# A short-conv decoder layer on eight cores: weight splits leave GpSimd, a new order for the first phase, and six units multiplied unsplit

## The chip, the cores and the metric

One Trainium2 chip, eight cores, one program on all of them with different tokens. The metric is the device time in microseconds of the slowest core, from one execution to the next; smaller is better. A profile is of one execution; times in it count from the first instruction of a core.

## What is computed

One layer (DEPTH is 1, mixer kind 0), cut from the reference to what runs:

```python
cond = jax.nn.silu(c)
mod = cond @ ada_w[i] + ada_b[i]
sh1, sc1, gt1, sh2, sc2, gt2 = [m[:, None, :] for m in jnp.split(mod, 6, axis=-1)]
h = rmsnorm(x, ln_mix_g[i]) * (1.0 + sc1) + sh1
b_gate, c_gate, xh = jnp.split(h @ sc_in, 3, axis=-1)
x = x + gt1 * ((b_gate * causal_dwconv(c_gate * xh, sc_conv)) @ sc_out)
h = rmsnorm(x, ln_ffn_g[i]) * (1.0 + sc2) + sh2
u, g = jnp.split(h @ ffn_up, 2, axis=-1)
x = x + gt2 * ((jax.nn.silu(causal_dwconv(u, ffn_conv)) * g) @ ffn_down)
```

Sizes: 2048 tokens, D 1024, F 2816, three taps, float32 in and out. cond is one row of 1024; ada_w is 1024 x 6144.

## The kernel before

**Tiling.** Each core has 256 tokens of its own and recomputes the tokens ahead of them that the two convolutions need: 260 columns for h of the first half (N1), 258 for the second (N2). Everything lies transposed, features on the 128 partitions and tokens along the row, so D is 8 chunks (NK) and F is 22 (NF). Every core reads all weights: 98 units of 128 x 1024 floats (512 KB), each eight 128 x 128 tiles. Units 0 to 23 are the mixer's input product (sc_in), 24 to 31 its output (U_OUT), 32 to 75 up (U_UP; even outputs are u, odd ones the gate g), 76 to 97 down (U_DOWN). ada_w comes in 48 blocks of 512 KB, (kind, chunk): first scale and shift of the first half by turns (blocks 0 to 15), then its gate and the second half's.

**Two-term products.** TensorE multiplies rounded floats (float32r). A weight unit is split: ScalarE copies it rounded to w_hi (L416), and VectorE (L609) or GpSimd (L380) makes w_lo = raw - w_hi; split_owner(n) says which of them. Activations are split likewise. `product` (L807) is then three matmuls per 128 x 128 tile, hi x hi (L811), lo x hi (L814), hi x lo (L815). w_hi and w_lo have 6 buffers, raw 7, ada 8.

**adaLN.** `add_up` (L530, instruction L535) multiplies one ada block by cond and sums along the row: one column of `mod`. `make_scale` (L547, L552) and `make_shift` (L538, L543 and L544, the second for the masked halo) turn columns into scale, shift and halo_shift, all on VectorE. `scale_h` (L581, L590) makes x * scale * rstd, `make_h_hi` on ScalarE (L429 and L430, halo and own columns apart) adds the shift and rounds, `make_h_lo` (L594, L602 twice) subtracts.

**The first phase.** Units 0 to 7 are laid chunk by chunk: unit k has the tiles of chunk k for outputs 0 to 7, so TensorE can begin as soon as chunk 0 of h is there, with eight open sums in the eight PSUM banks. Per chunk it needs ada blocks 2k and 2k+1, unit k and h of chunk k. Units 8 to 23 hold one output each, all eight chunks. rstd comes from a sum of squares on TensorE (L823), a mean on VectorE (L578), a power on GpSimd (L386), and a spread by TensorE (L836).

**The middle.** Every three mixer outputs give c, x and b of a chunk k: `copy_c` on ScalarE, `make_m` on VectorE (L615), the taps (ScalarE L445, VectorE L623 and L626), times b (L630), rounding on ScalarE (L449), y_lo (L634). Mixer-out begins with two open outputs, since the last y is late; `add_mixer` (L641) makes the new x, `square` its squares (L409), `make_v_hi` and `make_v_lo` (L454, L647) the unnormalised input v of the first six up outputs, which are rescaled by rstd later (`rescale`). Units 32 to 35 are again laid by chunks (two chunks, four outputs each). From output 6 on, up reads h_hi and h_lo.

**Order.** There is no planner at run time: the order on each engine is written out as a loop over steps s, one per unit. mixer_step, mixer_out_step, up_step say in which step the work of an output falls; splits_at(s) gives the units that are split in step s (two ahead in the first phase, four or five after it); ada_step(j) gives the step of an ada block: two per step in 0 to 7, one per step in 10 to 33, then one in every four. The engines wait for one another by counting semaphores. All loads are issued by SP in one queue: a load of unit n waits until w_lo of unit n-7 is made, a load of ada block j until block j-8 is summed; whatever is behind such a wait in the queue waits too. In the first phase the queue is c, x in four parts, cols (all small vectors), and then per chunk unit k, ada 2k, ada 2k+1.

h_hi, h_lo have rows of 260 floats; y_hi, y_lo (258) and v_hi, v_lo (260) lie in mid_hi, mid_lo, whose own rows for down are of 256.

## Time and profile before

| | us |
|---|---|
| median of 2 runs | 374.37 (372.99 to 375.75) |
| the profiled execution | 374.63 |
| its span, slowest core (core 4) | 373.0 |
| its span, fastest core (core 1) | 364.3 |
| TensorE busy on core 4 | 323.6 (87%) |
| VectorE busy | 283.7 (76%) |
| ScalarE busy | 156.2 (42%) |
| GpSimd busy | 83.5 (22%) |
| DMA, mean over the span | 212 GB/s, 79.2 MB |

How to read it: busy time is the time in which an engine had an instruction in work, waits for a port or a partner inside the instruction included. TensorE's matmuls overlap; what one costs in a stream is the distance between the starts of two. The granted clock is a share of 2.4 GHz. Numbers such as L609 are lines of the kernel.

### The profile page before, as it was taken

To read this page: it belongs to the slowest core of one execution; us is meant where nothing else is said; L and a number is where in the kernel's file an instruction comes from. 1 tells how busy PE (TensorE), PEld (TensorE's weight loads), DVE (VectorE), ACT (ScalarE), POOL (GpSimd) and SP (SyncE) were. 2 spreads that over 40 slices of the span, in tenths; PEclk is the share of its full clock that TensorE was granted. 3 is DMA by queue.
4 is the path that set the end of the run, shared out by engine and by line. 5 is a ranking of instruction groups with operands and counts; after the bars stand their busy time and mean duration, and the time that the engine had idled before them with its cause. 6 is when DMAs were issued, how large, how long until landed. Compare 5 with 4: busy or idle time off the path is not lost.

```text
span 373.0 us, 7028 instructions; the slowest of 8 cores (364.3 to 373.0 us)
## 1 busy us (share of the span) xinstructions
PE 323.6 (87%) x2426; PEld 317.8 (85%) x2426; DVE 283.7 (76%) x444; ACT 156.2 (42%) x250; POOL 83.5 (22%) x41
## 2 busy tenths in 40 slices
PE   4366674976999577988999999999999999999996
PEld 1256574976999577988999999999999999999996
DVE  1799997379999999999896999757877776554430
ACT  3231314451442423335365865553645546343300
POOL 0424343844355434653410000000000000000000
PEclk9997889798888768885788888888999999999999
DMA  7999987783999898733336477754777566755200
GB/s 175 322 336 333 336 256 195 204 278 124 285 335 326 285 280 268 245 112 115 118 119 217 166 235 248 256 171 134 261 245 221 211 174 189 261 171 166 77 14 30
DMA packets 22933, 79.20 MB, mean 212 GB/s; under 512 B 2545, under 2 KB 3697, under 8 KB 22898
## 3 DMA queue, kind: packets, MB, share of 16 engines
q1 hardware_dynamic: 22898, 78.75, 66.1%
q8 instruction: 20, 0.33, 0.3%
q14 instruction: 15, 0.12, 0.1%
HBM read 77.69 MB, written 1.05 MB: 211 GB/s over the span
## 4 chain that ended last, share of the span: by engine, by line
PE 65%; DVE 17%; issue 12%; DMA 2%; ACT 2%; SPq 1%; DVEq 1%; ACTq 0%
PE ps L811 22%; PE ps L814 21%; PE ps L815 21%; DVE ada L535 7%; DMA ada<-ada_t 2%; DVE w_lo L609 2%; DVE work L626 2%; DVE scale L552 1%; DVE h_lo L602 1%; ACT h_hi L430 1%; DVE shift L543 1%; DVE work L623 1%; DVE halo_shift L544 1%; DVE x L641 1%; SPq L337 0%
## 5 line engine op out<-in xcount | busy, mean ns | idle before, releaser
L811 PE MATMUL ps<-h_hi,w_hi 128*128 128x258 f32 (+2 forms) x496 | 151.0, 305 | 24.7 <-DVE h_lo L602 19.3
L814 PE MATMUL ps<-h_lo,w_hi 128*128 128x258 f32 (+2 forms) x496 | 149.8, 302 | 0.0
L815 PE MATMUL ps<-h_hi,w_lo 128*128 128x258 f32 (+2 forms) x496 | 149.7, 302 | 0.0
L811 PEld LDWEIGHTS ps<-h_hi,w_hi 128*128 128x128 f32 x496 | 105.7, 213 | 26.6 <-issue 26.6
L416 ACT ACTIVATE w_hi<-raw 128x1024 fp32r<-128x1024 f32 x98 | 101.9, 1050 | 29.2 <-PE ps L811 28.5
L814 PEld LDWEIGHTS ps<-h_lo,w_hi 128*128 128x128 f32 x496 | 105.8, 213 | 0.0
L815 PEld LDWEIGHTS ps<-h_hi,w_lo 128*128 128x128 f32 x496 | 105.7, 213 | 0.0
L380 POOL TENSOR_TENSOR w_lo<-raw,w_hi 128x1024 fp32r<-128x1024 f32 x31 | 79.0, 2553 | 87.2 <-ACT w_hi L416 87.2
L811 PE MATMUL ps<-mid_hi,w_hi 128*128 128x256 f32 (+2 forms) x288 | 85.7, 298 | 8.1 <-DVE mid_lo L634 6.7
L609 DVE TENSOR_TENSOR w_lo<-raw,w_hi 128x1024 fp32r<-128x1024 f32 x67 | 84.4, 1272 | 0.3 <-ACT w_hi L416 0.3
L814 PE MATMUL ps<-mid_lo,w_hi 128*128 128x256 f32 (+2 forms) x288 | 84.4, 293 | 0.0
L815 PE MATMUL ps<-mid_hi,w_lo 128*128 128x256 f32 (+2 forms) x288 | 84.4, 293 | 0.0
L811 PEld LDWEIGHTS ps<-mid_hi,w_hi 128*128 128x128 f32 x288 | 59.3, 206 | 8.8 <-issue 8.8
L535 DVE SCALAR_TENSOR_TENSOR ada<-ada,cond 128x1024 f32<-128x1024 f32 x48 | 64.8, 1349 | 0.1
L814 PEld LDWEIGHTS ps<-mid_lo,w_hi 128*128 128x128 f32 x288 | 59.5, 206 | 0.0
L815 PEld LDWEIGHTS ps<-mid_hi,w_lo 128*128 128x128 f32 x288 | 59.3, 206 | 0.0
L711 DVE SCALAR_TENSOR_TENSOR work<-ps,gate,x 128x256 f32<-128x256 f32 x8 | 3.9, 483 | 34.0 <-PE ps L815 34.0
L429 ACT ACTIVATE h_hi<-h,halo_shift 128x4 fp32r<-128x4 f32 (+1 forms) x16 | 4.7, 294 | 47.6 <-DVE halo_shift L544 38.3
L474 ACT ACTIVATE work<-ps,cols_sb 128x256 f32<-128x256 f32 x19 | 8.9, 469 | 35.4 <-PE ps L815 35.4
L685 DVE SCALAR_TENSOR_TENSOR work<-ps,cols_sb,work 128x256 f32<-128x256 f32 x19 | 9.1, 481 | 18.6 <-ACT work L474 18.6
L590 DVE SCALAR_TENSOR_TENSOR h<-x,scale,rstd 128x260 f32<-128x260 f32 (+1 forms) x14 | 19.3, 1378 | 2.7 <-DVE scale L552 1.6
L823 PEld LDWEIGHTS ps<-ones,sq 128*86 128x86 f32 (+1 forms) x56 | 6.6, 195 | 10.3 <-issue 10.3
(61 smaller groups left out, 201.5 us busy)
## 6 DMA issues: line engine op xcount, KB each, us to landing
raw<-weights SPq DMA_DIRECT2D x98, 512.0 KB, 5.4
ada<-ada_t SPq DMA_DIRECT2D x48, 512.0 KB, 9.9
x<-x_t SPq DMA_DIRECT2D x4, 260.0 KB, 4.9
out_t<-work SPq DMA_DIRECT2D x8, 128.0 KB, 3.0
cols_sb<-cols SPq DMA_DIRECT2D x1, 77.5 KB, 6.3
c_row_sb<-c_row SPq DMA_DIRECT2D x1, 4.0 KB
```

Of the source, the lines that this page charges most:

```text
L380: pool.tensor_tensor(w_lo[:, n % SPLIT, :], raw[:, n % RAW, :], w_hi[:, n % SPLIT, :].bitcast(F32), ALU.subtract).then_inc(w_lo_made["POOL ...
L416: act.activation(w_hi[:, n % SPLIT, :], raw[:, n % RAW, :], ACT.Copy).then_inc(w_hi_made, 1)
L474: act.activation(z(f), u[:, HALO:N2], ACT.Copy, scale=cols[:, tap:tap + 1]).then_inc(u_tapped, 1)
L535: dve.scalar_tensor_tensor(out=block_of, in0=block_of, scalar=1.0, in1=cond[:], op0=ALU.mult, op1=ALU.mult, accum_out=mod_sum[:, v * NK + ...
L590: dve.scalar_tensor_tensor(out=h[:, i % H_RING, 0:n], in0=x[:, k, tokens_of(stage)], scalar=scale[:, stage, k:k + 1], in1=ps[:, RSTD, 0:n] ...
L609: dve.tensor_tensor(w_lo[:, n % SPLIT, :], raw[:, n % RAW, :], w_hi[:, n % SPLIT, :].bitcast(F32), ALU.subtract).then_inc(w_lo_made["DVE"], 1)
L626: dve.scalar_tensor_tensor(out=y(k), in0=m(k)[:, 0:N2], scalar=tap(0), in1=y(k), op0=ALU.mult, op1=ALU.add).then_inc(conv_tap0, 1)
L685: dve.scalar_tensor_tensor(out=z(f), in0=u[:, 1:1 + OWN], scalar=tap(1), in1=z(f), op0=ALU.mult, op1=ALU.add).then_inc(u_tap1, 1)
L811: first = pe.matmul(out_cols, hi, v_hi, start=start, stop=False)
L814: pe.matmul(out_cols, hi, v_lo, start=False, stop=False)
L815: op = pe.matmul(out_cols, lo, v_hi, start=False, stop=stop)
L823: op = pe.matmul(ps[0:size, SUMS + g, 0:1], sq[:, slot, g * size:(g + 1) * size], ones[:, 0:1], start=first, stop=last)
```

## The change

1. GpSimd splits nothing. VectorE makes every w_lo; on GpSimd only the constants and the two powers are left.
2. Six units are never split (RAW_UNITS: 6, 7, 8, 17, 20, 22, all of the mixer's input product): TensorE multiplies raw weights by float32 h, one float32 matmul per tile in place of three. For it h of the first half stays whole in eight buffers (h_in). A load into the buffer of such a unit waits for TensorE (w_used) in place of w_lo_made.
3. First phase: VectorE makes xr = x * rstd one chunk ahead; ScalarE makes scale, shift and h = xr * scale + shift (make_first_h), then rounds it; h_lo is one operation. The halo is masked later, in copy_c. Splits are made one chunk after another (split(k) in chunk k). scale and shift of the second half, and the rounding of v's shift columns, go to ScalarE too.
4. SP's queue: c, x in two parts, then per chunk ada 2k, ada 2k+1, unit k; cols behind ada 1.
5. TensorE gets 14, 9 and 8 matmuls of ones by ones (128 float32 columns) around the sum of squares and the spread.
6. Step 8 has an order written by hand on ScalarE and VectorE; y_lo of chunk 2 and later is made in its own step; mixer-out begins with three open outputs (OPEN), its steps are one earlier; the last sums of squares and the spread of rstd stand inside the first two v units.
7. Rows of h, y and v are 320 floats long, the core's own 256 tokens in elements 64 to 319, halo and v's shift columns just ahead of them.

```diff
+LINE = 64
+H_ROW = 2 * HALO - (2 * HALO) % LINE + LINE + OWN
+H_AT = H_ROW - N1
+RAW_UNITS = (NK - 2, NK - 1, NK, 17, 20, 22)
+SPLIT_UNITS = [n for n in range(UNITS) if n not in RAW_UNITS]
+OPEN = 3
 def mixer_out_step(d):
-    return U_OUT + max(1, d) + 1
+    return U_OUT + max(OPEN - 1, d)
 def split_until(s):
     if s < TILES:
-        return s + 2 + (s == TILES - 1)
+        return NK + 1
     return min(UNITS, s + 4 + (s > TILES))
-def split_owner(n):
...
             def load_weights(n):
                 if n >= RAW:
-                    sp.wait_ge(w_lo_made[split_owner(n - RAW)], split_count(n - RAW))
+                    if n - RAW in RAW_UNITS:
+                        sp.wait_ge(w_used, n - RAW + 1)
+                    else:
+                        sp.wait_ge(w_lo_made, splits_to(n - RAW))
...
-            for k in range(NK - 1):
-                load_weights(k)
+            for k in range(NK):
                 load_ada(2 * k)
                 load_ada(2 * k + 1)
-            load_ada(2 * NK - 2)
-            load_weights(NK - 1)
-            load_ada(2 * NK - 1)
+                if k == 0:
+                    sp.dma_start(cols[:], cols_in).then_inc(const_loaded, 16)
+                load_weights(k)
...
+            def make_first_h(k):
+                act.wait_ge(xr_made, k + 1)
+                act.wait_ge(shift_made, k + 1)
+                act.activation(h_in(k), h_in(k), ACT.Identity, scale=scale[:, 0, k:k + 1], bias=shift[:, 0, k:k + 1]
+                               ).then_inc(h_made, 1)
...
+            split(0)
+            act.wait_ge(bias_made, 1)
+            for k in range(NK):
+                make_scale(0, k)
+                if k > 0 and k not in RAW_UNITS:
+                    split(k)
+                make_shift(0, k)
+                if k == 0:
+                    copy_rstd(0)
+                make_first_h(k)
+                make_first_h_hi(k)
...
             dve.wait_ge(cond_made, 1)
             for k in range(NK):
                 add_up(2 * k)
-                if k > 0:
-                    make_h_lo(0, k - 1)
-                make_scale(0, k)
-                scale_h(0, k)
                 add_up(2 * k + 1)
-                make_shift(0, k)
-            make_h_lo(0, NK - 1)
+                if k == 0:
+                    split(0)
+                    make_xr(0)
+                if k + 1 < NK:
+                    make_xr(k + 1)
+                if k > 0 and k not in RAW_UNITS:
+                    split(k)
+                if k not in RAW_UNITS:
+                    make_first_h_lo(k)
+            make_first_h_lo(NK - 2)
...
+                if s == TILES:
+                    make_m(0)
+                    make_first_h_lo(NK - 1)
+                    make_y(0)
+                    make_m(1)
+                    split(NK + 1)
+                    make_m(2)
+                    make_y(1)
...
+            def warm_up(times):
+                for _ in range(times):
+                    pe.matmul(ps[:, SUMS - 1, 0:P], ones[:], ones[:], start=True, stop=True)
...
+            def raw_product(n, o, k, tile):
+                cut = slice(HALO, N1) if o % 3 == 2 else slice(0, N1)
+                return pe.matmul(ps[:, o % BANKS, 0:cut.stop - cut.start], raw[:, n % RAW, tile * P:(tile + 1) * P],
+                                 h_in(k)[:, cut], start=k == 0, stop=k == NK - 1)
...
             def up_product(n, o, k, tile):
-                cut = slice(HALO, N2) if o % 2 == 1 else slice(0, N2)
+                cut = slice(2 * HALO, N1) if o % 2 == 1 else slice(HALO, N1)
...
+            warm_up(14)
             pe.wait_ge(squares_added, NK // 2)
             sum_squares(0, 0, True, True)
+            warm_up(9)
             spread_rstd(0)
+            warm_up(8)
```

## Rows read from the trace of the kernel before

**Rows 1.** Cores: span and mean granted clock.
```profile
core 0: 366.8 us, clock 0.948
...
core 4: 373.0 us, clock 0.877
```

**Rows 2.** Windows, core 4 by stage: length, busy (count) per engine, PEclk, DMA, GB/s.
```profile
0.00:69.00 69.00, 39.20 (x209) 35.08 (x210) 51.32 (x89) 20.83 (x35) 26.41 (x19) 0.89 0.87 271
69.00:127.00 58.00, 52.37 (x389) 51.76 (x387) 51.64 (x62) 22.43 (x34) 28.26 (x12) 0.86 0.88 271
127.00:165.00 38.00, 30.00 (x220) 29.66 (x221) 36.75 (x56) 13.21 (x22) 19.92 (x7) 0.76 0.73 233
165.00:200.00 35.00, 32.01 (x218) 31.49 (x218) 30.44 (x62) 18.86 (x36) 8.90 (x4) 0.72 0.45 151
200.00:310.00 110.00, 110.00 (x869) 110.00 (x868) 86.93 (x148) 61.85 (x106) 0.00 (x0) 0.90 0.63 206
```

**Rows 3.** Timeline 124 to 147, core 4: VectorE's row, GpSimd's row (start, us, ...).
```profile
124.17 2.45 DVE L626 SCALAR_TENSOR_TENSOR work<-work,cols_sb 128x258 f32<-128x258 f32 x1
...
123.96 2.38 POOL L380 TENSOR_TENSOR w_lo<-raw,w_hi 128x1024 fp32r<-128x1024 f32 x1 [3.96 <-ACT w_hi L416]
```

**Rows 4.** Groups by form, core 4: names, shapes, count | busy us, mean ns | idle before.
```profile
L609 DVE TENSOR_TENSOR w_lo<-raw,w_hi 128x1024 fp32r<-128x1024 f32 x67 | 84.4, 1272 | 0.3 <-ACT w_hi L416 0.3
...
L535 DVE SCALAR_TENSOR_TENSOR ada<-ada,cond 128x1024 f32<-128x1024 f32 x48 | 64.8, 1349 | 0.1
...
L590 DVE SCALAR_TENSOR_TENSOR h<-x,scale,rstd 128x260 f32<-128x260 f32 x7 | 15.9, 2275 | 1.6 <-DVE scale L552 1.6
...
L626 DVE SCALAR_TENSOR_TENSOR work<-work,cols_sb 128x258 f32<-128x258 f32 x8 | 14.0, 1744 | 0.9
L552 DVE SCALAR_TENSOR_TENSOR scale<-mod_sum,scale_bias,cols_sb 128x1 f32<-128x1 f32 x16 | 12.1, 754 | 1.0
L647 DVE SCALAR_TENSOR_TENSOR mid_lo<-x,scale,mid_hi 128x258 fp32r<-128x258 f32 x8 | 10.1, 1278 | 0.0
...
L590 DVE SCALAR_TENSOR_TENSOR h<-x,scale,rstd 128x258 f32<-128x258 f32 x7 | 3.4, 480 | 1.2 <-ACT rstd L421 1.2
```

**Rows 5.** Timeline 52 to 72 of VectorE, core 4: one chunk of the first phase.
```profile
54.90 1.21 DVE L535 SCALAR_TENSOR_TENSOR ada<-ada,cond 128x1024 f32<-128x1024 f32 x1
...
58.10 0.22 DVE L552 SCALAR_TENSOR_TENSOR scale<-mod_sum,scale_bias,cols_sb 128x1 f32<-128x1 f32 x1
58.56 2.57 DVE L590 SCALAR_TENSOR_TENSOR h<-x,scale,rstd 128x260 f32<-128x260 f32 x1 [0.24 <-DVE scale L552]
61.05 1.21 DVE L535 SCALAR_TENSOR_TENSOR ada<-ada,cond 128x1024 f32<-128x1024 f32 x1
```

**Rows 6.** Windows of 15 us, core 4: the last two columns are DMA share and GB/s.
```profile
0.00:15.00 15.00, 4.75 (x12) 2.11 (x12) 4.74 (x10) 5.68 (x7) 2.80 (x9) 1.00 0.83 227
...
30.00:45.00 15.00, 9.37 (x54) 8.71 (x53) 14.20 (x26) 3.91 (x9) 4.89 (x3) 0.77 1.00 338
```

**Rows 7.** Timeline 0 to 60: records of two 512-column float32 matmuls (their weight loads).
```profile
3.64 0.33 PEld L860 LDWEIGHTS ps<-c_row_sb,ones 1*128 1x128 f32 x1 [0.52 <-issue]
...
4.49 0.33 PEld L860 LDWEIGHTS ps<-c_row_sb,ones 1*128 1x128 f32 x1 [0.52 <-issue]
```

**Rows 8.** Timelines of TensorE, core 0, at clock 1.0: an up gate output, then down.
```profile
226.07 0.28 PE L811 MATMUL ps<-h_hi,w_hi 128*128 128x256 f32 x1
...
226.42 0.29 PE L811 MATMUL ps<-h_hi,w_hi 128*128 128x256 f32 x1
...
330.01 0.28 PE L811 MATMUL ps<-mid_hi,w_hi 128*128 128x256 f32 x1
...
330.35 0.28 PE L811 MATMUL ps<-mid_hi,w_hi 128*128 128x256 f32 x1
```

**Rows 9.** Timeline of TensorE, core 4, around 210: three matmuls apart.
```profile
209.99 0.30 PE L811 MATMUL ps<-h_hi,w_hi 128*128 128x256 f32 x1
...
210.39 0.30 PE L811 MATMUL ps<-h_hi,w_hi 128*128 128x256 f32 x1
```

More of the change, by code:

```diff
@@ L387, in take_rstd @@
                                    ALU.pow).then_inc(rstd_made, 1)
-            for s in range(LAST_STEP):
-                if s == 0:
-                    take_rstd(0)
-                if s == U_UP + 1:
-                    take_rstd(1)
-                for n in splits_at(s):
-                    if split_owner(n) == "POOL":
-                        split(n)
+            for stage in range(2):
+                take_rstd(stage)
         @block.scalar
@@ new lines, in make_shift @@
+            def make_shift(stage, k):
+                v = 3 * stage * NK + k
+                act.wait_ge(ada_done, shift_done(stage, k))
+                if stage == 1:
+                    act.activation(halo_shift[:, k:k + 1], mod_sum[:, v:v + 1], ACT.Identity, scale=cols[:, V_MASK:V_MASK + 1],
+                                   bias=halo_bias[:, k:k + 1])
+                act.activation(shift[:, stage, k:k + 1], mod_sum[:, v:v + 1], ACT.Identity,
+                               bias=cols[:, V_ADA + v:V_ADA + v + 1]).then_inc(shift_made, 1)
@@ L436, in copy_c @@
                     act.wait_ge(m_made, k - Y_RING + 1)
-                act.activation(c_copy(k), ps[:, 3 * k % BANKS, 0:N1], ACT.Copy).then_inc(c_copied, 1)
+                halo = 2 * HALO
+                act.activation(c_copy(k)[:, 0:halo], ps[:, 3 * k % BANKS, 0:halo], ACT.Copy, scale=cols[:, V_MASK:V_MASK + 1])
+                act.activation(c_copy(k)[:, halo:N1], ps[:, 3 * k % BANKS, halo:N1], ACT.Copy).then_inc(c_copied, 1)
             def tap_m(k):
@@ L523, in _ @@
                         silu(f)
-                for k in range(NK):
+                for k in range(2):
                     if mixer_step(3 * k + 2) == s:
@@ L594, in make_h_lo, with make_xr @@
-            def make_h_lo(stage, k):
-                i = stage * NK + k
-                n = N1 if stage == 0 else N2
-                halo = 2 * HALO if stage == 0 else HALO
-                dve.wait_ge(shift_made, i + 1)
-                dve.wait_ge(h_hi_made, i + 1)
-                for cut, by in ((slice(0, halo), halo_shift), (slice(halo, n), shift)):
-                    op = dve.scalar_tensor_tensor(out=h_lo[:, k, cut], in0=h[:, i % H_RING, cut], scalar=by[:, stage, k:k + 1],
-                                                  in1=h_hi[:, k, cut].bitcast(F32), op0=ALU.add, op1=ALU.subtract)
+            def make_xr(k):
+                dve.wait_ge(rstd_spread if k == 0 else rstd_copied, 1)
+                dve.tensor_tensor(h_in(k), x[:, k, :], ps[:, RSTD, 0:N1] if k == 0 else rstd[:], ALU.mult).then_inc(xr_made, 1)
@@ new lines, in make_h_lo @@
+            def make_h_lo(k):
+                dve.wait_ge(shift_made, NK + k + 1)
+                dve.wait_ge(h_hi_made, NK + k + 1)
+                for cut, by in ((slice(0, HALO), halo_shift[:, k:k + 1]), (slice(HALO, N2), shift[:, 1, k:k + 1])):
+                    to = slice(cut.start + HALO, cut.stop + HALO)
+                    op = dve.scalar_tensor_tensor(out=h_lo[:, k, to], in0=h[:, k % H_RING, cut], scalar=by,
+                                                  in1=h_hi[:, k, to].bitcast(F32), op0=ALU.add, op1=ALU.subtract)
@@ L874, in _ @@
                         pe.wait_ge(rstd_copied, 1)
-                    in_product(k, o, k, o)
-            for o in range(TILES, IN_OUTS):
+                    if k in RAW_UNITS:
+                        first_product(k, o)
+                        continue
+                    cut = slice(HALO, N1) if o % 3 == 2 else slice(0, N1)
+                    op = product(k, o, ps[:, o, 0:cut.stop - cut.start], h_hi[:, k, cut], h_lo[:, k, cut], k == 0, False, False)
+                    if o == TILES - 1:
+                        op.then_inc(w_used, 1)
+            for o in range(TILES, IN_OUTS):
+                prev = o - BANKS
+                if o in RAW_UNITS:
+                    pe.wait_ge(raw_loaded[o % RAW], 16 * (o // RAW + 1))
+                    pe.wait_ge((c_copied, m_made, y_made)[prev % 3], prev // 3 + 1)
+                    for k in range(NK):
+                        op = raw_product(o, o, k, k)
+                        if k == 0:
+                            op.then_inc(w_used, 1)
+                    op.then_inc(chunk_done, 1)
+                    continue
+                pe.wait_ge(h_ready, NK)
                 take_unit(o)
-                prev = o - BANKS
                 pe.wait_ge((c_copied, m_made, y_made)[prev % 3], prev // 3 + 1)
```

324 lines of the change are left out of this document (171 added, 153 removed).

## The prediction

> **What bounds the kernel now.** I read the cores first, then the busy time by stretch, then the groups of instructions, then single stretches in order of time. The slowest core is core 4, 373.0 us at a mean granted clock of 0.877; core 0 does the same work in 366.8 us at 0.948 [rows 1]. The stretches of core 4 are cut where a stage of the program ends: chunk-by-chunk first phase to 69, the other 16 mixer-in units to 127, mixer-out to 165, the four interleaved up units and the next four up outputs to 200, the rest of up to 310, down to the end [rows 2]. From 200 on TensorE is busy all the time until the last few us, so there only the number and the pitch of matmuls count. Before 200 it is busy for 39.2 of 69, 52.4 of 58, 30.0 of 38 and 32.0 of 35 us, while VectorE is busy for 51.3, 51.6, 36.8 and 30.4.
>
> Part of VectorE's busy time is waiting. One tap of the convolution took 2.45 us from 124.17, beside a GpSimd split that ran 123.96 to 126.34 [rows 3]: it ended 0.28 us after GpSimd did. The groups say how often [rows 4]: h of stage 0 takes 2.275 us for 260 columns, that of stage 1 0.480 for 258, and GpSimd has most of its splits beside stage 0. With 0.48 as the free duration of such a [128x258] operation, and 0.22 and 1.21 as those of scale and of an ada block [rows 5], the excess is 7 x 1.80 = 12.6 (L590), 8 x 1.26 = 10.1 (L626), 16 x 0.53 = 8.5 (L552), 8 x 0.80 = 6.4 (L647), 48 x 0.14 = 6.7 (L535): 44 us, all ahead of 200. In the first phase this sets the pitch: the first ada block of successive chunks starts at 54.90 and 61.05, 6.15 us apart, 2.57 of them one blocked h [rows 5]. The transfers don't: they ran at 338 GB/s [rows 6], so a chunk's three blocks of 0.524 MB take 1.573/338 = 4.65 us.
>
> **The change, part by part.**
>
> *Splits off GpSimd.* VectorE makes 67 of the 98 splits at 1.27 us now [rows 4], GpSimd the other 31. Six units are no longer split, so VectorE makes 92: 25 more, +32 us. Off VectorE go the blocking (44 or more) and scale, shift and halo shift, about 0.6 us for each of 16 chunks, 9 us. Net about -21 us, to some 260 busy. ScalarE takes over small operations and the affine h; it is busy for 20.8 us of the first 69 [rows 2], so another 1 to 1.5 us per chunk lie beside the transfers. If ScalarE had no such room they would cost up to 8 x 1.5 = 12 us.
>
> *First phase.* Per chunk VectorE now has two ada blocks (2.6 with the gap between them), xr, h_lo (0.43 each, as long as a 258-column operation or a little less) and a split (1.27, not for chunks 6 and 7): 4.7 us, and 3.5 for the last two. That is as long as the transfers, 4.65. Bytes up to the last block of the phase: 1.15 MB of x and cols and 24 x 0.524, 13.7 MB; 227 GB/s in the first 15 us and 338 after them [rows 6] bring them by 15 + (13.7 - 3.4)/0.338 = 45.5 us. VectorE starts with ada 0 near 13: 13 + 6 x 4.7 + 2 x 3.5 = 48. Then h 0.5 and eight raw products. The first phase ends at 52 in place of 69.5: **-17.5**. ada ahead of weights only changes which block is last; cols now lands behind ada 1, and take_mean behind it, in a stretch that the transfers set. The 31 warm-up matmuls have 128 float32 columns; float32 takes two records of 0.85 us for 512 columns [rows 7], so one takes 0.43 us at 1.2 GHz and half at 2.4. 14 of them end at 12.4, 0.8 after the squares were there; 9 and 8 stand beside the power on GpSimd and beside xr and h. At worst 3 us on the first matmul, hidden because the last chunk waits for its own data. Below nothing they can go: matmuls at 2.4 GHz sooner, which is hidden by the same data.
>
> *Raw units.* A raw product is one float32 matmul in place of three. 512 columns in two records of 0.85 are 3.3 ns a column, at the lower level. Three split matmuls of this size take 226.42 - 226.07 = 0.35 to 0.36 us at full clock [rows 8]. Four passes of 260 at 2.4 GHz are 0.43, four at the pitch of a split pass 0.48. I take 0.445, nearest to the streaming rate: 48 products x 0.085 = +4 us of TensorE (3.5 to 6), 3 of them ahead of unit 23.
>
> *Mixer-in, 69.5 to 126.6 now.* 12 split units x 24 x 0.120 = 34.7, 32 raw products 14.2, the joint at unit 8 (m 0, h_lo 7, y 0, m 1, split 9 on VectorE take 3.8, raw unit 8 covers 3.6) 1.5, and 0.5 for the part at a lower clock: 51. VectorE needs per step one ada block 1.14 net of overlap, 0.8 of a split and a third of m and y, 2.8 to 3.1; TensorE 2.9 to 3.5. **-6.** Six loads (13, 14, 15, 24, 27, 29) now wait for TensorE to have used a raw unit, and the ada loads queue behind them on SP; each still comes three units ahead of its split, about 9 us. Without that lead each would cost some 5 us.
>
> *Mixer-out, 38.8 us now.* With three outputs open and y_lo made in its own step, 63 products (8 us) cover the last y (3.7), and VectorE's step is add, v_lo, split, ada: 3.3 against 3.2 + 0.6. Eight units x 24 x 0.133 [rows 9] = 25.5, six sums of squares 4: 30. **-8.8.**
>
> *The v units and two more, 34.9 us now.* 8 x 3.2 = 25.6, two sums and the spread 2, joints 2: 29.6. The power on GpSimd (about 2 us) now has five outputs of TensorE's work beside it. **-5.3.**
>
> *Rows of 320.* Down reads rows that all start alike: 330.35 - 330.01 = 0.34 for three, 0.1133 each. Up's 256-column matmuls, from rows of 260 and two elements in, take 0.119 [rows 8]. I take 0.1133 for the 18 gate outputs left, 432 x 0.006 = **-2.6**. For the 258- and 260-column ones the bounds are nothing and the same 0.006 x about 1,220 = -7; they still begin inside a line, so I take nothing.
>
> *Clock.* Core 4 was granted 0.81 for most of 97 to 260. If that lasts equally long, 37 us more of it fall on a stretch that only TensorE bounds, at 0.133 in place of 0.119: **+3.9**. And **+3** for joints that I can't see.
>
> Sum on the profiled span: 373.0 - 17.5 - 6 - 8.8 - 5.3 - 2.6 + 3.9 + 3 = 339.7; with the 1.6 us between span and time (374.6 for this execution, median of the runs 374.4): **341 us**, 8.9% less. Its own range is 330 to 350.
>
> **Rivals.**
>
> *The lower clock lasts* (chance 0.13). Denser work may hold 0.81 to the end. In: 12 x 24 x 0.133 + 32 x 0.54 + 1.5 = 57; out 30; v 29.6; 36 up outputs 112; down 528 x 0.131 = 69; joints and tail 6: 52 + 57 + 30 + 29.6 + 112 + 69 + 6 = 356 + 1.6, **357 us**. For it: both levels stand in one kernel. Against it: core 4 was back at 1.0 from 260 on, with TensorE as dense as before. The Trainium skill (TensorE: Matmul & The Clock Gate, "What's actually happening") says that dense matmuls on most cores of a die bring it to 13/16 of the clock for as long as the load lasts; by that rule the forecast would be the 357 of this rival. This trace agrees on the level (0.81 on core 4), not on its lasting.
>
> *Transfers become the bound of the middle* (0.16). Units 8 to 33 need 26 weight and 24 ada blocks, 26.2 MB: 78 us at 338 GB/s, under TensorE's 88; but at the 271 GB/s that 69 to 127 shows [rows 2] 97, which is 9 more: **350 us**, and 361 if nothing is won there. For it: SP now waits for TensorE. Against: 271 was a mean with waits for free buffers in it.
>
> *It does little* (0.06): the blocked time moves to other waits, 366 to 374.
>
> *Slower* (0.04): VectorE's long operations are not GpSimd's doing but come from transfers or from ScalarE. Then the 44 us stay, the 25 splits add 32 and 9 go: 373 + 23 - 3 + 1.6 = **395 us**. It decides once less than 15 of the 44 us go. Against it: the 2.45 ends with GpSimd's instruction [rows 3].
>
> **How the numbers follow.** Forecast 0.61, the four rivals 0.39. Two per cent, 7.5 us, is about what a measurement here can tell. The range goes down to full clock throughout (341 - 3.9, and 12 less for the some 115 us of TensorE-bound work that the sum prices at 0.133 in place of 0.119: 325) and up past the clock and transfer cases to 362; about 2 in 10 lie outside. Faster than 366.9: 0.61 + 0.13 + 0.15 = 0.89, the same 0.07, slower 0.04.
>
> **What would show it.** GpSimd busy below 5 us; VectorE near 260 with no h or tap over 0.6 us; the first phase over at 52, unit 31 at 133, down begun near 277; gate matmuls at 0.113 and raw products at 0.445. Wrong would be: ada blocks still 6 us apart, loads landing later than their split, TensorE at 0.81 from 60 to the end.

## The result and the profile after

The kernel after takes **321.82 us** (321.18 to 322.45, 11 runs) where the kernel before took 375.01 in the same measurement (368.51 to 379.11, 10 runs): ratio 0.867 with a 95% interval of 0.862 to 0.872, so 13.3% faster. The ratio compares fast executions alone: in some executions of a program on all eight cores the cores of one die show a lower granted clock, and the ten of the kernel before, like its profiled one, hold such slower ones, so that 321.82/375.01 would be 0.858. The forecast was 341 us and its range 325 to 362: the sign and most of the parts came as forecast, the size was 19 us short, and the time lies 3 us under the range. The profiled execution took 321.46 us.

The cores of the kernel after (span and mean granted clock), to be held against [rows 1]:

```profile
core 0: 318.8 us, clock 1.000
...
core 4: 318.6 us, clock 0.999
...
core 7: 319.9 us, clock 1.000
```

In this profile no core was granted 0.81 at any time, and core 4, the slowest before with 0.877, is as fast as the others. In all executions of this kernel on this chip the mean clock of every core was 0.993 or more.

The same stages as in [rows 2], cut where they end now; slowest core 7; columns as there (busy us and count of TensorE, its weight loads, VectorE, ScalarE, GpSimd, then clock, DMA share and GB/s):

```profile
0.00:53.00 53.00, 39.25 (x256) 34.34 (x257) 35.68 (x64) 25.05 (x50) 3.02 (x9) 1.00 0.94 302
53.00:104.00 51.00, 50.21 (x359) 47.65 (x358) 45.64 (x77) 24.62 (x45) 0.00 (x0) 1.00 1.00 323
104.00:129.00 25.00, 25.00 (x221) 25.00 (x220) 23.60 (x41) 17.27 (x37) 0.00 (x0) 1.00 1.00 333
129.00:156.00 27.00, 26.03 (x221) 25.50 (x220) 23.86 (x52) 18.43 (x42) 0.85 (x1) 1.00 0.85 279
156.00:257.00 101.00, 101.00 (x864) 101.00 (x864) 86.87 (x149) 62.05 (x106) 0.00 (x0) 1.00 0.70 227
257.00:319.90 62.90, 60.10 (x531) 59.91 (x529) 26.89 (x31) 19.16 (x19) 0.00 (x0) 1.00 0.41 127
```

TensorE is now busy for all but some 2 us of everything from 53 to the end of down (some 317): 50.2 of 51, 25.0 of 25, 26.0 of 27, 101 of 101. Idle time is left in the first phase only (39.3 of 53). The transfers run at 323 to 333 GB/s where they ran at 271 and 233.

The groups of VectorE's instructions, by form, that answer to [rows 4] (count, busy us, mean ns, idle before):

```profile
L663 DVE TENSOR_TENSOR w_lo<-raw,w_hi 128x1024 fp32r<-128x1024 f32 x92 | 111.0, 1217 | 2.8 <-ACT w_hi L419 2.4
...
L601 DVE SCALAR_TENSOR_TENSOR ada<-ada,cond 128x1024 f32<-128x1024 f32 x48 | 57.8, 1217 | 0.2
...
L680 DVE SCALAR_TENSOR_TENSOR work<-work,cols_sb 128x258 f32<-128x258 f32 x8 | 3.9, 486 | 0.9
...
L701 DVE SCALAR_TENSOR_TENSOR mid_lo<-x,scale,mid_hi 128x258 fp32r<-128x258 f32 x8 | 3.7, 480 | 0.0
```

The forms that were long are short now: the second tap 0.486 us where it had 1.744, v_lo 0.480 where it had 1.278, an ada block 1.217 where it had 1.349. VectorE makes 25 splits more and is busy for 242.5 us in place of 283.7; GpSimd for 3.9 in place of 83.5.

One chunk of the first phase on VectorE (timeline, core 7), against [rows 5]:

```profile
33.96 1.22 DVE L601 SCALAR_TENSOR_TENSOR ada<-ada,cond 128x1024 f32<-128x1024 f32 x1
...
36.25 0.42 DVE L632 TENSOR_TENSOR sq<-x,rstd 128x260 f32<-128x260 f32 x1
36.72 1.22 DVE L663 TENSOR_TENSOR w_lo<-raw,w_hi 128x1024 fp32r<-128x1024 f32 x1
38.11 0.43 DVE L637 TENSOR_TENSOR h_lo<-sq,h_hi 128x260 fp32r<-128x260 f32 x1 [0.17 <-ACT h_hi L456]
38.46 1.22 DVE L601 SCALAR_TENSOR_TENSOR ada<-ada,cond 128x1024 f32<-128x1024 f32 x1
```

The first ada blocks of two chunks start 38.46 - 33.96 = 4.50 us apart, a split and h_lo included; before it was 6.15 without the h_lo of the same chunk being any faster. The transfers need 4.65 of it by the forecast and show a DMA share of 1.00 from 15 us on, so VectorE and the transfers set this pitch together.

TensorE's pitch in the kernel after (timelines, core 7): three matmuls of a gate output, three of down, and records of raw float32 products:

```profile
220.96 0.28 PE L867 MATMUL ps<-h_hi,w_hi 128*128 128x256 f32 x1
...
221.30 0.28 PE L867 MATMUL ps<-h_hi,w_hi 128*128 128x256 f32 x1
...
300.28 0.28 PE L867 MATMUL ps<-mid_hi,w_hi 128*128 128x256 f32 x1
...
300.62 0.28 PE L867 MATMUL ps<-mid_hi,w_hi 128*128 128x256 f32 x1
...
82.97 1.47 PE L879 MATMUL ps<-sq,raw 128*128 128x258 f32 x6
84.28 1.03 PE L879 MATMUL ps<-more_h,raw 128*128 128x258 f32 x4
```

A gate matmul costs 0.34/3 = 0.113 to 0.114 us. Before it cost 0.119 in the mean over core 0 (the three of [rows 8], 0.35 us, give 0.117). One of down costs 0.113 as before. Six float32 records take 84.28 - 82.97 = 1.31 us, 0.218 each; a raw product has two of them, 0.437.

### The profile page after: what moved, and what is told of

Read it like the earlier page. It is cut to its first block, busy times and chain, and to the rows that moved or that the text cites. A ratio compares the mean times of both kernels' runs of the same rounds, so it can differ in the third digit from the quotient of the medians.

```text
span 319.9 us, 7024 instructions; the slowest of 8 cores (318.6 to 319.9 us)
## 1 busy us (share of the span) xinstructions
PE 301.6 (94%) x2440; PEld 293.4 (92%) x2440; DVE 242.5 (76%) x410; ACT 166.6 (52%) x296; POOL 3.9 (1%) x10
## 4 chain that ended last, share of the span: by engine, by line
PE 71%; DVE 9%; ACT 7%; issue 7%; DMA 4%; SPq 1%; DVEq 0%; ACTq 0%
PE ps L867 22%; PE ps L871 22%; PE ps L870 22%; PE ps L879 6%; DVE ada L601 4%; DMA raw<-weights 4%; ACT w_hi L419 3%; DVE w_lo L663 2%; DVE h_lo L656 1%; ACT h_hi L456 1%; ACT shift L444 1%; DVE x L695 1%; DVE h L646 1%; ACT sq L451 1%; ACT h L451 1%
## 5 line engine op out<-in xcount | busy, mean ns | idle before, releaser
L867 PE MATMUL ps<-h_hi,w_hi 128*128 128x258 f32 (+2 forms) x448 | 127.3, 284 | 9.5 <-DVE h_lo L637 8.3
L870 PE MATMUL ps<-h_lo,w_hi 128*128 128x258 f32 (+2 forms) x448 | 125.7, 281 | 0.0
L871 PE MATMUL ps<-h_hi,w_lo 128*128 128x258 f32 (+2 forms) x448 | 125.6, 280 | 0.0
L663 DVE TENSOR_TENSOR w_lo<-raw,w_hi 128x1024 fp32r<-128x1024 f32 x92 | 111.0, 1217 | 2.8 <-ACT w_hi L419 2.4
L867 PEld LDWEIGHTS ps<-h_hi,w_hi 128*128 128x128 f32 x448 | 84.1, 188 | 11.8 <-issue 11.7
L871 PEld LDWEIGHTS ps<-h_hi,w_lo 128*128 128x128 f32 x448 | 84.5, 189 | 0.0
L870 PEld LDWEIGHTS ps<-h_lo,w_hi 128*128 128x128 f32 x448 | 84.1, 188 | 0.1
L601 DVE SCALAR_TENSOR_TENSOR ada<-ada,cond 128x1024 f32<-128x1024 f32 x48 | 57.8, 1217 | 0.2
L517 ACT ACTIVATE work<-work 128x256 f32<-128x256 f32 x22 | 9.2, 418 | 9.2 <-DVE work L731 9.0
L879 PE MATMUL ps<-more_h,raw 128*128 128x260 f32 (+1 forms) x48 | 11.4, 383 | 0.3 <-ACT more_h L451 0.3
```

The costliest lines, as they stand in the source:

```text
L517: act.activation(z(f), z(f), ACT.Silu).then_inc(silu_made, 1)
L601: dve.scalar_tensor_tensor(out=block_of, in0=block_of, scalar=1.0, in1=cond[:], op0=ALU.mult, op1=ALU.mult, accum_out=mod_sum[:, v * NK + ...
L663: dve.tensor_tensor(w_lo[:, n % SPLIT, :], raw[:, n % RAW, :], w_hi[:, n % SPLIT, :].bitcast(F32), ALU.subtract).then_inc(w_lo_made, 1)
L867: first = pe.matmul(out_cols, hi, v_hi, start=start, stop=False)
L870: pe.matmul(out_cols, hi, v_lo, start=False, stop=False)
L871: op = pe.matmul(out_cols, lo, v_hi, start=False, stop=stop)
```

## The experiments

The theory (A): the blocked VectorE operations go with GpSimd's splits, TensorE becomes the bound nearly everywhere, and the rest of the gain over the forecast is the clock, which the forecast took as 0.81 for a long stretch. Rivals (B) name, for each part of the change, a share of the gain that belongs to it alone or to something else. Eight of the kernels ran on a second chip, where the kernel before takes 382 to 383 us; the four with zero weights on a third, where it takes 380.95.

### The changed kernel again, on the second chip

No edit.

> The changed kernel unaltered, as the measure for the runs beside it. On a chip where the kernel before takes 375 us it should take 322 again; on the chip of the first four experiments (before: 382) the theory that a granted clock of 0.81 is a matter of the chip and of dense work says 340 to 344; the theory that the changed kernel with its warm-ups never falls to 0.81 says 322.

Measured: 343.18 us (342.66 to 344.59) against 382.95 (381.02 to 383.19), ratio 0.898 (0.886 to 0.910). So the same kernel takes 21.4 us more than on the first chip, and the clock accounts for it, as worked out below. The cores:

```profile
core 0: 337.9 us, clock 0.906
...
core 7: 341.3 us, clock 0.902
```

Its windows on core 0 (columns as above), the 16 other mixer-in units, the 36 up outputs from the ninth on, and down:

```profile
53.00:104.00 51.00, 51.00 (x326) 48.44 (x325) 44.20 (x73) 24.71 (x45) 0.00 (x0) 0.81 0.98 315
...
164.00:270.00 106.00, 106.00 (x839) 106.00 (x838) 84.31 (x146) 60.55 (x103) 0.00 (x0) 0.88 0.70 214
270.00:335.00 65.00, 64.89 (x535) 64.69 (x533) 26.93 (x30) 19.57 (x20) 0.00 (x0) 0.92 0.41 121
```

326 matmul instructions fit into 51 us where 359 did at 1.00. The first phase, which TensorE does not bound, ends at 52.6 on this core and at 52.4 on core 0 of the first chip: up to there the clock is 1.00 on both. On core 7 the stretches at 0.81 add up to some 177 us; at a pitch of 0.133 in place of 0.114 to 0.120 that is 10 to 14% of them, 17 to 25 us, which holds the 21.4. What differed between the chips was not an edit: the clock is a condition of the run.

### Zero weights: what the limit on the clock depends on

The packing of the mixer's and the feed-forward weights returns zeros, so sc_in, sc_out, ffn_up and ffn_down are left out of the computation's values; all instructions, transfers and adaLN's work stay. In this and the other three runs that hold it, the times stand for the same stream of instructions on other data.

```diff
-    return w.reshape(UNITS, P, TILES * P)
+    return np.zeros((UNITS, P, TILES * P), np.float32)
```

> The changed kernel, all instructions and transfers as they are, with every mixer and ffn weight zero, so that the products are zero (adaLN weights stay real). On the chip where the changed kernel took 343: theory A (0.81 is a limit on what the multiplications of all cores draw) says granted clock 1.0 from the first phase to the end and 321 to 323, the time of the other chip; theory B (it follows from the pattern of TensorE's work in time, whatever the numbers) says 0.81 in the same stretches and 343.

Measured: 321.60 us (321.05 to 324.7, 6 runs), every core at 0.995 to 1.000, on a chip where the kernel before, with its real weights, has mean clocks of 0.87 to 0.90. The same stream of instructions at full clock takes what it took on the first chip (321.8). The changed kernel with its real weights was not run on this third chip. That it would have had 0.81 there is inferred from the second chip, where the kernel before has mean clocks like these and the changed kernel had 0.90. The inference is likely but not shown: on the first chip, too, the kernel before had 0.81 (on cores 4 and 5) and the changed one had none, with real weights. If the third chip is like the second, the 0.81 and the 21 us go away with the products that are not zero. The Trainium skill (TensorE: Matmul & The Clock Gate, "Seeing it yourself") calls the 13/16 level a limit on peak current that comes once three cores of a die run dense matmuls, holds while the load lasts, and that all-zero operands do not trip. The prediction names another section of the page for it. The zero weights are in line with its last part (1.00 where the kernel before with real weights had 0.88). The first chip does not agree with the first part: eight cores with TensorE busy for 94% of the span held 1.00. Nor does the second chip agree on the lasting: with TensorE busy throughout, core 7 went back and forth from 174 us on, mostly 15 us at 0.81 and 4 to 9 us at 1.00. The measurements decide.

### 25 splits back on GpSimd

The rule of the kernel before says who splits, on the changed kernel's order; of its 31 GpSimd units, six are now raw.

```diff
+def split_owner(n):
+    if n < TILES + 4:
+        return "POOL"
+    if n < U_UP - 4:
+        return "DVE" if n % 3 == 0 else "POOL"
...
+            for n in SPLIT_UNITS:
+                if n == U_UP + 5:
+                    take_rstd(1)
+                if split_owner(n) == "POOL":
+                    split(n)
```

> The changed kernel with 25 of its 92 splits given back to GpSimd, by the owner rule of the kernel before; all else as changed. Theory A (a GpSimd split holds up the VectorE instruction beside it): VectorE loses 25 splits of 1.22 us (30 us) but some 25 of its other instructions take about 2 us longer, so its busy time stays near 240 and the time rises by 10 to 25 us, to 332 to 347, most of it in the first phase (chunks 5.5 to 6 us apart in place of 4.6). Theory B (the long instructions had another cause): no VectorE instruction grows, VectorE is 30 us less busy, and the time stays at 322 or falls a little.

Measured: 358.8 us (357.55 to 362.13), 15.6 more than the changed kernel on this chip. The groups of VectorE and GpSimd, by form, on the slowest core 6:

```profile
L690 DVE TENSOR_TENSOR w_lo<-raw,w_hi 128x1024 fp32r<-128x1024 f32 x67 | 80.8, 1217 | 0.6 <-ACT w_hi L444 0.5
L626 DVE SCALAR_TENSOR_TENSOR ada<-ada,cond 128x1024 f32<-128x1024 f32 x48 | 73.1, 1542 | 0.0
L728 DVE SCALAR_TENSOR_TENSOR mid_lo<-x,scale,mid_hi 128x258 fp32r<-128x258 f32 x8 | 10.1, 1278 | 0.0
...
L416 POOL TENSOR_TENSOR w_lo<-raw,w_hi 128x1024 fp32r<-128x1024 f32 x25 | 68.9, 2765 | 76.1 <-ACT w_hi L444 75.8
```

and its timeline in the first phase:

```profile
33.20 2.37 POOL L416 TENSOR_TENSOR w_lo<-raw,w_hi 128x1024 fp32r<-128x1024 f32 x1 [3.00 <-ACT w_hi L444]
34.78 1.08 DVE L662 TENSOR_TENSOR h_lo<-sq,h_hi 128x260 fp32r<-128x260 f32 x1 [1.66 <-ACT h_hi L481]
35.78 1.21 DVE L626 SCALAR_TENSOR_TENSOR ada<-ada,cond 128x1024 f32<-128x1024 f32 x1
```

GpSimd's split ends at 35.57; h_lo, started at 34.78, ends 0.29 us after it, as the tap did in [rows 3]. It costs 1.08 in place of 0.43. v_lo is back at exactly 1.278, and an ada block costs 1.542. VectorE has 30 us fewer of splits to make here (80.8 against 111.0) and is busy for 11 us more (253.4 against 242.5). The chunks of the first phase that have a split start 5.36 us apart in place of 4.55, and on core 0 the phase ends at 57.9 in place of 52.6. The Trainium skill (SBUF — State Buffer, "SBUF: two separate sides") has the two engines take turns on a shared pair of ports for whole instructions when a VectorE operation reads two tensors beside a GpSimd one; both traces agree, with 2.45 beside 2.38 and 1.08 ending behind 2.37.

The same edit on zero weights says what it costs at full clock:

> 25 splits back on GpSimd, with zero weights, so that the cost shows at full clock. With real weights it was 359 against 343 at a clock of 0.89. If it is VectorE's and not TensorE's time that is lost, it is at least as large at full clock: +16 to +22 us on the changed kernel with zero weights; if most of it came from a lower clock, +5 to +10.

Measured: 346.52 us (342.32 to 347.95) against 321.6: 25 us. Part of it is single cores (344.6 to 346.4 us in three of its four runs), of which more below; seven of the eight cores of the profiled execution stand at 337.6 to 339.7, 19 to 20 above the 318.4 to 320.0 of the zero-weight kernel. Either way the loss is larger than the 15.6 with 0.81. That TensorE, slower there, hides part of a late VectorE would explain it, and so in part would the falls to half the clock below; no run takes the two apart. Windows of its core 7:

```profile
53.00:104.00 51.00, 46.96 (x331) 44.18 (x330) 43.82 (x59) 21.93 (x43) 21.09 (x8) 1.00 0.92 297
104.00:129.00 25.00, 21.93 (x157) 20.75 (x156) 24.29 (x29) 12.30 (x26) 15.99 (x6) 0.94 1.00 334
```

TensorE is idle for 4 of 51 and 3 of 25 us there, with VectorE's time filled by 59 and 29 instructions where it had 77 and 41. Short falls to half the clock follow such holes (the 0.94), 17 us in all on this core.

### The kernel before with all its splits on VectorE

The mirror of it: only the blocking is taken out of the kernel before, which keeps its order, its queue, its rows of 260 and 98 splits.

```diff
 def split_owner(n):
-    if n < TILES + 4:
-        return "POOL"
...
     return "DVE"
...
+                if k < NK - 1:
+                    for n in splits_at(k):
+                        split(n)
```

> The kernel before with all 98 splits on VectorE and nothing else changed. Theory A: h (L590), the tap (L626), v_lo (L647) fall to 0.48 us each, VectorE's busy time is 284 - 50 + 31 x 1.22 = 272 us, and the time falls from 375 to 350 to 362. Theory B: they stay long, VectorE is at 320 us, and the time rises to 385 to 400.

Measured: 374.68 us (374.03 to 375.03) against 382.4, ratio 0.981 (0.978 to 0.984): 7.7 us won, where theory A wanted 350 to 362 us. Its groups on the slowest core 6:

```profile
L601 DVE TENSOR_TENSOR w_lo<-raw,w_hi 128x1024 fp32r<-128x1024 f32 x98 | 118.4, 1218 | 12.5 <-ACT w_hi L408 12.4
...
L618 DVE SCALAR_TENSOR_TENSOR work<-work,cols_sb 128x258 f32<-128x258 f32 x8 | 3.9, 488 | 0.9
...
L582 DVE SCALAR_TENSOR_TENSOR h<-x,scale,rstd 128x260 f32<-128x260 f32 x7 | 3.4, 490 | 1.6 <-DVE scale L544 1.6
```

and the wait that says why (what waited, for whom: us in total, times, longest):

```profile
DVE w_lo L601 <- ACT w_hi L408: 12.4, 7, 1.9
```

Its core 0 right behind the first phase (the same kind of wait), and its window of mixer-out:

```profile
PE ps L806 <- DVE w_lo L601: 7.2, 1, 7.2
...
134.50:161.40 26.90, 26.90 (x226) 26.90 (x225) 25.81 (x57) 10.94 (x20) 0.00 (x0) 0.91 0.94 309
```

The operations are as short as in the kernel after: h for 260 columns 0.490 where it was 2.275, the tap 0.488. With the run before this one, which put the splits back and made them long again, that shows the blocking to be GpSimd's doing, and the slower rival of the forecast falls. But in the old order VectorE, which waits in its queue behind a split for ScalarE's w_hi, stands still for 12.4 us in seven waits, all in the first phase; that phase ends at 75.0 on core 0, later than the 69 of before. The edit has a cost of its own besides: it puts no split into the last chunk, so units 8 and 9 are split behind the phase, and TensorE stands still for 7.2 us until w_lo of unit 8 is there, at 82.4. So 1.9% is what the first part of the change is worth in this order, not what it is worth at best. Behind the hole the gain is plain: mixer-out, still with two open outputs and y_lo late, takes 26.9 us on core 0 where core 0 of the kernel before (first chip) took 39, and the v units with two more take 29.0 where it took 36. That the rest of the first phase's gain comes from the split of chunk k placed in chunk k and from scale, shift and h moved to ScalarE is argued from these waits; no run has that order alone.

### Single parts, undone one at a time on the second chip

Each stands against 343.18 us of the changed kernel, whose own runs there spread over 1.9 us (342.66 to 344.59). A difference of less than that is not told from noise by the times alone. The profiled execution gives the end of the first phase on eight cores; for the changed kernel its mean is 53.1.

**The warm-up matmuls out** (all 31).

```diff
-            warm_up(14)
...
-            warm_up(9)
...
-            warm_up(8)
```

> The changed kernel without the 31 warm-up matmuls. Theory A (the prediction's: whatever they do to the clock is hidden by the transfers of the first phase): first chunks in part at 1.2 GHz, the first phase ends within 1 us of where it did, 321 to 323 in all. Theory B (they are what keeps the clock up): TensorE falls back to 1.2 GHz between chunks, the first phase ends 3 to 8 us later, and stretches with a granted clock of 0.81 return: 325 to 340.

Measured: 344.4 us (343.74 to 344.77), +1.2, within the spread. TensorE stays at half the clock until 25.4 us on core 0 (0.215 us a matmul, 0.120 behind it), so the first chunk's products take longer; the first phase ends at 54.5 in place of 52.6 on core 0, and 0.8 us later in the mean of the eight. So they are nearly hidden, as the forecast said, and bring at most a microsecond or so.

**Rows of 260.**

```diff
-H_ROW = 2 * HALO - (2 * HALO) % LINE + LINE + OWN
+H_ROW = N1
```

> The changed kernel with rows of 260 floats for h, y and v: the core's own tokens then start at element 4 of a row, 16 bytes in, the rows 1040 bytes apart. Theory A (what counts is the start at a multiple of 64 floats): the 456 gate matmuls of 256 columns go back from 0.1135 to 0.119 us, +2.7 us, 324 to 325. Theory B (a start at a multiple of 16 bytes is enough, and the kernel before missed that by starting two floats in): 0.1135 stays, 322.

Measured: 343.6 us (343.15 to 344.67), +0.4, within the spread. While the clock is 0.81 a 256-column matmul takes 0.133 us whatever its rows.

**Three of the six raw units split again.**

```diff
-RAW_UNITS = (NK - 2, NK - 1, NK, 17, 20, 22)
+RAW_UNITS = (NK - 2, NK - 1, NK)
```

> The changed kernel with only units 6, 7 and 8 unsplit; 17, 20 and 22 are split again. Theory A (raw units save VectorE time that the middle needs): VectorE 3 x 1.22 us more, TensorE 24 x 0.085 = 2 us less, the time 0 to +2 us. Theory B (TensorE bounds the middle): -1.5 to -2 us.

Measured: 340.65 us (340.04 to 340.9), **2.5 us faster** than the changed kernel, and the two ranges don't touch.

**Two open outputs in mixer-out.**

```diff
-OPEN = 3
+OPEN = 2
```

> The changed kernel with two outputs open at the start of mixer-out in place of three (42 products ahead of the last y in place of 63). By the prediction's numbers (the last y takes 3.7 us, 42 products 5.0 us) nothing is lost, 0 to +0.5 us; if the last y is later than that, TensorE waits in front of the eighth chunk, +1 to +3 us.

Measured: 343.08 us (341.76 to 344.03), no difference. Mixer-out ends at 135.3 on core 0 in place of 135.6: on this chip it makes no hole that 21 fewer products stand ahead of the last y.

**A weight unit ahead of its ada blocks in the queue, and cols ahead of all.**

```diff
             for k in range(NK):
-                load_ada(2 * k)
-                load_ada(2 * k + 1)
                 if k == 0:
                     sp.dma_start(cols[:], cols_in).then_inc(const_loaded, 16)
                 load_weights(k)
+                load_ada(2 * k)
+                load_ada(2 * k + 1)
```

> The changed kernel with the weight unit and cols ahead of the two ada blocks of each chunk in SP's queue, as before the change. Theory A (the first phase ends when its last block has landed, whichever that is): the last h comes 1.5 us later than with ada first, since it is behind ada 15, which is now last: +1 to +1.5 us. Theory B (VectorE sets the pitch): +-0.3 us.

Measured: 344.61 us (343.85 to 346.62), +1.4, but the two ranges overlap. The first phase ends 1.0 us later on core 0 (53.6 for 52.6) and only 0.3 us later in the mean of the eight cores. So it is not shown that this order of the queue is worth anything.

### Rows and raw units again, at full clock

On the second chip the clock hid what these two do, so both were run on zero weights against the 321.6 of the changed kernel on zero weights.

**Rows of 260:**

> Rows of 260 floats with zero weights, beside the changed kernel with zero weights. If the clock stays at 1.0 the row length shows alone: theory A (a start at a multiple of 64 floats counts) +2.7 us, gate matmuls at 0.119 in place of 0.1135; theory B (16 bytes are enough) 0.

Measured: 326.33 us (326.25 to 326.4), **+4.7**. Timelines of TensorE on core 0, of a gate output, then down:

```profile
222.82 0.28 PE L867 MATMUL ps<-h_hi,w_hi 128*128 128x256 f32 x1
...
223.18 0.28 PE L867 MATMUL ps<-h_hi,w_hi 128*128 128x256 f32 x1
...
300.01 0.28 PE L867 MATMUL ps<-mid_hi,w_hi 128*128 128x256 f32 x1
...
300.37 0.28 PE L867 MATMUL ps<-mid_hi,w_hi 128*128 128x256 f32 x1
```

Three gate matmuls take 0.36 in place of 0.34. Over all of them the mean pitch is 0.1187 in place of 0.1140, on the 456 of this kernel 2.1 us; 2.7 was expected. But down, which reads rows of 256 in both kernels, also takes 0.36 for three: 0.1177 in place of 0.1133, on 528 matmuls 2.3 us more. Its end minus the end of up is 62.2 us on core 0 in place of 59.8.

All eight cores of this run have 0.1177 in down. The kernel before has rows of 260 too, though from another start, and its down ran at 0.1134 on all eight cores, beside gate matmuls at 0.119. So rows of 260 alone don't bring the longer pitch in down, and why this run has it everywhere stays open. It also spoils the reading of the gate matmuls: a core at the longer pitch runs them at 0.1177 with rows of 320 too (below), so that anything from 0.5 to 2.1 us can be the rows'. What speaks for the rows is the first chip, 0.119 before and 0.114 after with down at 0.113 in both.

The second level comes without any edit too. In the changed kernel on the second chip, stretches at clock 1.0 show both 0.1133 and 0.1177 for the same matmuls at the same addresses (core 4: 0.1133 from 295 to 302, 0.118 from 317 on). And with zero weights in single cores:

**Three raw units split again:**

> Units 17, 20, 22 split again, with zero weights. With real weights this was 2.5 us faster at a clock of 0.9. Theory A (raw units save VectorE and transfers time in the middle, which is short of it at full clock): 0 to +2 us. Theory B (raw products cost TensorE time at any clock): -2 us.

Measured: 326.16 us (323.86 to 328.19), +4.6 in the median, but in two of its four runs one core alone was 4 us behind the other seven. Cores of the profiled one:

```profile
core 0: 321.8 us, clock 0.995
core 1: 326.6 us, clock 1.000
```

and its timelines, three matmuls of down at clock 1.0, on core 0:

```profile
300.02 0.28 PE L867 MATMUL ps<-mid_hi,w_hi 128*128 128x256 f32 x1
...
300.36 0.28 PE L867 MATMUL ps<-mid_hi,w_hi 128*128 128x256 f32 x1
```

and on core 1:

```profile
300.24 0.28 PE L867 MATMUL ps<-mid_hi,w_hi 128*128 128x256 f32 x1
...
300.60 0.28 PE L867 MATMUL ps<-mid_hi,w_hi 128*128 128x256 f32 x1
```

0.34 on core 0 and 0.36 on core 1, which has this pitch from the first gate output to the end of down; that makes the 4 us. In two of its six runs the changed kernel on zero weights, too, had one core at 322.8 or 323.2 beside seven at 318.0 to 320.2. What is left to the edit itself is the difference of the other cores: 321.6 to 322.7 against 318.4 to 320.0, **+2.8**. Windows of 103 to 128 us, core 0, of four kernels. First zero weights with six raw units:

```profile
103.00:128.00 25.00, 25.00 (x220) 25.00 (x220) 23.46 (x41) 17.19 (x37) 0.00 (x0) 1.00 1.00 333
```

Zero weights with three raw units:

```profile
103.00:128.00 25.00, 23.49 (x202) 23.06 (x202) 24.44 (x42) 16.71 (x34) 0.00 (x0) 1.00 1.00 330
```

Real weights, second chip, six raw units:

```profile
103.00:128.00 25.00, 25.00 (x187) 24.65 (x186) 19.18 (x34) 13.28 (x27) 0.00 (x0) 0.82 0.99 310
```

And real weights, second chip, three raw units:

```profile
103.00:128.00 25.00, 25.00 (x202) 25.00 (x202) 24.25 (x42) 16.50 (x34) 0.00 (x0) 0.86 1.00 335
```

At 1.00 VectorE is busy for 23.5 of 25 us with six raw units; three more splits (3 x 1.22 = 3.7) make it 24.4 and TensorE, which had no idle time, now has 1.5 us of it in this window. TensorE gains at first (unit 23 is done at 101.4 in place of 102.5) and gives back more in mixer-out (unit 31 at 129.7 in place of 127.9). At 0.81 TensorE has the longer work, VectorE has slack (19.2 of 25), and on core 0 a raw unit takes 4.1 to 4.2 us against 3.2 for a split one: 3 x 0.95 = 2.9 us; 2.5 were measured. So the raw units are worth +2.8 or -2.5 by the clock that is granted.

## Why the prediction was right and where it was wrong

**What bounds the kernel, and the blocking: right, and larger than said.** Taking GpSimd's splits away made every long operation short, twice (the kernel after, and the kernel before with its splits on VectorE), and putting them back made them long. The excess was put at 44 us from five groups; with the others that shrank too (w_lo 67 x 0.055, y_lo from 0.889 to 0.421, shift, the halo's h_lo) it was some 59, and so VectorE is at 242.5 busy where "some 260" stood. This had no part in the sum.

**First phase, -17.5: right.** It ends at 53.4 on core 7 (52 was said), 52.4 on core 0. What the sum did not show is that the first edit alone does not bring it: in the old order the kernel without blocking ends the phase at 75.

**Raw units, +4: the price of a product right (0.445 said, 0.437 measured), its place too.** Whether they pay depends on which engine has slack, which the prediction did not price; the runs give +2.8 us for three of them at full clock and -2.5 at 0.81.

**Mixer-in, -6: right**, 50.1 us from 53.4 to 103.5 where 51 stood. SP's new waits for TensorE show in no transfer: the DMA share is 1.00 from 53 to 129. The rival in which transfers bound the middle (350 us) falls on its rate, 323 to 333 GB/s and not 271; its reason was sound in one way, since share 1.00 says that little more is to be had there.

**Mixer-out, -8.8, and the v units with two more, -5.3: direction right, size short by 4.5 and 2.9 us.** They take 25.5 and 26.7 us where 30 and 29.6 stood. Both were priced at 0.133 per matmul; at the 0.120 that ran, the same counts give 8 x 24 x 0.013 = 2.5 less for each. The other 2 us of mixer-out are its sums of squares and joints, put at 4 and worth 25.5 - 8 x 24 x 0.120 = 2.5, and rounding. The reason given for the -8.8 was in part the wrong one, though: it named three open outputs and y_lo in its own step. With two open outputs nothing was lost on the second chip, and the kernel before without GpSimd's splits, with neither, has mixer-out at 26.9. Going by these two runs, on another chip, what won this stage is mostly that VectorE's operations are no longer blocked.

**Rows of 320, -2.6: borne out for the gate outputs** (0.114 for 0.119, between two kernels that differ in more than rows), and right that the 258- and 260-column matmuls gain nothing (0.1205 and 0.120 as before). At full clock the run without it lost 4.7 us, but 2.3 of them in down by the second pitch level, which no step of the prediction had and which can be in the other 2.1 as well.

**Clock, +3.9: this is the step that failed.** It said that core 4 would be at 0.81 as long as before, and the prices above took 0.133 over some 115 us. On the measured chip no core of the profiled execution fell to 0.81 at all. The trace of the kernel before held the sign of it: only cores 4 and 5 were ever at 0.81 there. Core 0 has none; its mean of 0.948 comes from 38.5 us at half the clock, nearly all before 200. Its up outputs from the ninth on, to be held against the 110 us of core 4 in [rows 2]:

```profile
200.00:304.00 104.00, 104.00 (x869) 104.00 (x868) 86.27 (x148) 61.62 (x105) 0.00 (x0) 1.00 0.69 218
```

These some 6 us were core 4's own, and the sum carried them over. Taken together the prediction itself put this at 3.9 + 12 = 15.9 us, which gives 325 with nothing else changed; the **+3** for joints that could not be seen was the other miss (there were none, 36 up outputs take 101.3 us = 18 x 24 x (0.1205 + 0.114)), and 325 less 3 is the 322 measured. The range's lower end was full clock with the allowance for joints kept, so two misses on the same side put the time just outside. By stages the forecast of the span is 19.8 us too long: 13.1 in up (6 from core 4's clock, the 3.9, the 3), 4.5 in mixer-out, 2.9 in the v units, 0.9 in mixer-in, less 1.4 in the first phase and 0.2 in down.

The stages, with the ends of each in us from the start of the core; before from the cuts of [rows 2], after and second chip from the last matmul of each on TensorE:

| stage over | before, core 4 | forecast | after, core 7 | the same kernel on the second chip, core 7 |
|---|---|---|---|---|
| first phase | 69 | 52 | 53.4 | 53.3 |
| unit 23, mixer-in | 127 | 103 | 103.5 | 108.8 |
| unit 31, mixer-out | 165 | 133 | 129.0 | 135.3 |
| eighth up output | 200 | 162.6 | 155.7 | 161.2 |
| last up output | 310 | 277 | 257.0 | 272.0 |
| end of the span | 373.0 | 339.7 | 319.9 | 341.3 |

The last column is near the forecast and is no proof of it: there 0.81 held for 177 us, more than forecast, and cost it in mixer-in and down, while mixer-out, the v units and up were shorter than forecast. Measured against its own kernel before (382.95) the ratio of 0.898 is close to the forecast's 341/374.4 = 0.911.

**The rivals.** "The lower clock lasts" (357 us) came on no chip as it was priced; on the second chip it alternated between the two levels to the end. "Does little" falls with the result, and "slower" with the two runs on GpSimd's splits.

What stays open: why the first chip kept 1.00 under a denser load than that of the kernel before, which lost the clock on cores 4 and 5 there; whether the third chip would have had 0.81 with real weights; what sets which of the two pitches at clock 1.0 a core gets; and whether three open outputs matter at full clock, which was not tried.

## What to carry to other kernels

When VectorE operations of one form have two durations, look for GpSimd instructions that end just before them, and price the whole gain only with an order in which the freed engine has its next operand ready: on the second chip 1.9% came from moving the splits in the old order and 10% from the whole change. Before a sum starts from the slowest core, look whether its clock is that of the others: here six of eight cores never had the 0.81 that the sum carried on. Write the sum once at each clock level that the traces of the kernel show, and give the clock a range of its own, since the same code took 321.8 and 343.2 us on two chips. A trade of VectorE's time for TensorE's (raw float32 products) should be measured at both levels before it is kept, as it changed sign here.

## What the runs showed that was not expected

- The 0.81 level depends on the chip and, as far as the third chip may be likened to the second, on the data: the changed kernel had 1.00 throughout on the first chip with real weights, 0.90 on average on the second, and 1.00 on a third with zero weights, where the kernel before with real ones had 0.87 to 0.90.
- At clock 1.0 a 256-column matmul has two pitches, 0.1133 and 0.1177 us, for the same code and addresses. A core keeps one for a long stretch; one that has the longer throughout ends some 4 us later and sets the time of all eight.
- The effect of a part can differ by the clock: 25 splits on GpSimd cost 15.6 us on the second chip and 19 to 25 at full clock. Rows of 260 cost 0.4 us (not separable) and 4.7, of which about half lies in down, whose rows the edit doesn't touch.
